# Five projection blocks by Strassen's seven products ahead of the attention, with less filling left for the mixers

## The edit

Five blocks (mqk, hf, hq and the gate blocks g0 and g1) are no longer filling. Each is computed after fk, ahead of the attention, as two column halves of seven half-size products each (Strassen's scheme in Winograd's form): `h` is split in two halves of the contraction and two of the tokens, the weight block likewise. A product is 4 matmuls of 128x128 by 128x512. GpSimd forms the sums and differences of `h` (once) and of the weights (four for each block); ScalarE copies two partial results of each half, VectorE adds up the four results, and SyncE stores them.

The other 64 units remain as filling. The piece of filling becomes a quarter unit (2 matmuls) and the lists are dealt anew; a number in a list was halves and is now quarters. The semaphores of the new steps are older ones that are no longer used.

```diff
-        TRANSPOSED = {3, 6, 7} | set(range(10, 16))
+        SBLOCKS = ["mqk", "hf", "hq", "g0", "g1"]
+        NS = len(SBLOCKS)
+        TBLOCKS = ["fv", "fq", "fk", *SBLOCKS]
...
-        FOX_FIRST, FOX_FILL = 2, ((1, 1), (1, 1, 1))
-        CONV_FILL = [2, 2, 2, 1]
-        ML_FILL, ML_LAST = [1, 2, 1], 3
-        HG_FILL = [8, 1, 1, 1, 1, 1, 1, 1, 0, 1, 1, 3]
+        FOX_FIRST, FOX_FILL = 12, ((1, 1), (1, 1, 1))
+        CONV_FILL = [4, 4, 4, 2]
+        ML_FILL, ML_LAST = [2, 2, 2], 6
+        HG_FILL = [6, 2, 2, 2, 2, 2, 1, 1, 0, 1, 1, 4]
...
-                for k in range(z * KD // 2, (z + 1) * KD // 2):
+                for k in range(z * KD // 4, (z + 1) * KD // 4):
...
+            b11, b12, b21, b22 = (hT[:, 4 * k:4 * k + 4, BW * h:BW * (h + 1)] for k, h in product(range(2), range(2)))
+            g.tensor_tensor(tf3, b22, b12, ALU.subtract).then_inc(s_tform, 1)
...
+            def weight_forms(b):
+                w = slot(("w", 3 + b))
+                a11, a12, a21, a22 = (w[:, 4 * k:4 * k + 4, FF * i:FF * (i + 1)] for i, k in product(range(2), range(2)))
...
+                g.tensor_tensor(wf3, a11, a21, ALU.subtract).then_inc(s_wform, 1)
+                link(g.tensor_tensor(a21, a21, a22, ALU.add))
...
-            for u in range(U_B + 2):
+            for u in range(U_B):
                 project(u)
...
+            def seven_product(x, l, r, first=True):
+                for k in range(4):
+                    mm = t.matmul(bank(x), l[:, k, :], r[:, k, :], start=first and k == 0, stop=(k == 3), skip_group_check=not first)
+                mm.then_inc(s_prod, 1)
...
+                seven_product(x, a11, b11)
+                pe.wait_ge(s_wform, WF0 + 4 * b + 1)
...
+                seven_product(z, cut(wf3), tf3)
...
+                pe.wait_ge(s_copy, CP0 + 2 * g + 1)
+                seven_product(x, a12, b21, first=False)
+                pe.wait_ge(s_wform, WF0 + 4 * b + 3)
...
+                seven_product(y, cut(wf2), tf2)
...
+                pe.wait_ge(s_copy, CP0 + 2 * g + 2)
+                seven_product(x, a21, tf1)
+                pe.wait_ge(s_add, AD0 + 5 * g + 2)
+                seven_product(z, a22, tf4, first=False)
+                pe.wait_ge(s_wform, WF0 + 4 * b + 4)
+                pe.wait_ge(s_add, AD0 + 5 * g + 3)
+                seven_product(x, cut(wf4), b22, first=False)
+
+            for b in range(NS):
+                for c in range(2):
+                    seven(b, c)
...
+            for g in range(2 * NS):
+                x, y, z = (0, 1, 2) if g % 2 == 0 else (1, 0, 2)
...
+                link(v.tensor_tensor(u2s, p1s, bank(y), ALU.add))
+                dve.sem_inc(s_add, 1)
+                link(v.tensor_tensor(u3s, u2s, bank(z), ALU.add))
```

More of the change, by code:

```diff
@@ L159, in layer_kernel @@
         hln = [view(8192, T)] + [hE0] * 3
+        tf1, tf4, tf2, tf3 = (view(at, 4, BW) for at in (12288, 14336, 18432, 20480))
+        wf2, wf3, wf4 = (view(at, 4, FF) for at in (16384, 17408, 22528))
+        p1s, u2s, u3s = (view(at, BW) for at in (25088, 24576, 23552))
         gt = [view(12288 + 512 * j, BW) for j in range(3)]
@@ L220, in layer_kernel @@
         past, over, items = view(12000, NV)[0:NE, :], view(12040, 4)[0:NE, :], view(12048, 3, NV)[0:NE]
-        TBLOCKS = ["fv", "fq", "fk", "mqk", "mv", "mo", "hf", "hq", "hi", "hg"]
+        SBLOCKS = ["mqk", "hf", "hq", "g0", "g1"]
+        NS = len(SBLOCKS)
+        TBLOCKS = ["fv", "fq", "fk", *SBLOCKS]
+        TBLOCKS += [n for n in ("mqk", "mv", "mo", "hf", "hq", "hi", "hg", "g0", "g1", "g2", "g3", "g4", "g5") if n not in SBLOCKS]
         NADA, NLATE = 4, 4 * D // (BW // 2)
@@ L231, in layer_kernel @@
         ADA = (0, 2, 1, 3)
-        TRANSPOSED = {3, 6, 7} | set(range(10, 16))
+        TRANSPOSED = {q for q, n in enumerate(TBLOCKS) if n in ("mqk", "hf", "hq", "g0", "g1", "g2", "g3", "g4", "g5")}
         NU, U_B = 8 * 16, 24
+        U_S = U_B + 8 * NS
         FSTEPS = FH // 2 * NT
-        FOX_FIRST, FOX_FILL = 2, ((1, 1), (1, 1, 1))
-        CONV_FILL = [2, 2, 2, 1]
-        ML_FILL, ML_LAST = [1, 2, 1], 3
-        HG_FILL = [8, 1, 1, 1, 1, 1, 1, 1, 0, 1, 1, 3]
-        FOX_HALVES = FOX_FIRST + FSTEPS // 2 * sum(sum(f) for f in FOX_FILL)
-        assert FOX_HALVES + sum(CONV_FILL) + NT * sum(ML_FILL) + ML_LAST + HH * sum(HG_FILL) == 2 * (NU - U_B - 2)
+        FOX_FIRST, FOX_FILL = 12, ((1, 1), (1, 1, 1))
+        CONV_FILL = [4, 4, 4, 2]
+        ML_FILL, ML_LAST = [2, 2, 2], 6
+        HG_FILL = [6, 2, 2, 2, 2, 2, 1, 1, 0, 1, 1, 4]
+        FOX_QUARTERS = FOX_FIRST + FSTEPS // 2 * sum(sum(f) for f in FOX_FILL)
+        assert FOX_QUARTERS + sum(CONV_FILL) + NT * sum(ML_FILL) + ML_LAST + HH * sum(HG_FILL) == 4 * (NU - U_S)
         fox_place = lambda n: (n // NT, NT - 1 - n % NT)
@@ L245, in layer_kernel, with unit_count @@
         fox_step = [n for n in range(FSTEPS) for _ in range(fox_chunks(n))]
-        U_C = U_B + 2 + FOX_HALVES // 2
-        assert FOX_HALVES % 2 == 0
+        U_C = U_S + FOX_QUARTERS // 4
+        assert FOX_QUARTERS % 4 == 0
+        def unit_count(u):
+            return u if u < U_B else u - 8 * NS
         def unit_bank(u):
-            return u % 2 if U_B + 2 <= u < U_C else u % 3
+            return u % 2 if U_S <= u < U_C else u % 3
         def bank_free(u):
-            if U_B + 2 <= u < U_C:
-                return max(u - 1, U_B + 2)
-            return max(u - 2, U_C) if u >= U_C else u - 2
+            n = unit_count(u)
+            if U_S <= u < U_C:
+                return max(n - 1, U_B)
+            return max(n - 2, unit_count(U_C)) if u >= U_C else n - 2
+        seven_rows = lambda b, c: [8 * b + v for v in (2 * c, 5 + 2 * c, 4 + 2 * c, 1 + 2 * c)]
+        stored = [r for b in range(NS) for c in range(2) for r in seven_rows(b, c)] + list(range(8 * NS, NU - U_B))
+        stored_as = {r: o for o, r in enumerate(stored)}
         slot = lambda b: ada3 if b == ("ada", 3) else ring[:, place[b] % 3]
         flat = lambda v: v.rearrange("p a n -> p (a n)")
-        R_MQK, R_MV, R_MO, R_HF, R_HQ, R_HI, R_HG, R_G = (8 * j for j in range(8))
+        row_of = {n: 8 * (q - 3) for q, n in enumerate(TBLOCKS) if q >= 3}
+        R_MQK, R_MV, R_MO, R_HF, R_HQ, R_HI, R_HG = (row_of[n] for n in ("mqk", "mv", "mo", "hf", "hq", "hi", "hg"))
         early = ExitStack()
@@ L324, in layer_kernel @@
                     e_T, e_red, e_idx, e_lists, e_sc, *e_w[2:], *e_v[2:]]
+        s_tform, TF0 = s_rs, 1
+        s_wform, WF0 = s_vt, 1
+        s_prod, PR0 = s_cond, 1
+        s_copy, CP0 = s_rows, 1
+        s_add, AD0 = s_er, 2
         class Chain:
@@ L349, in block_done @@
                 eng.wait_ge(s_adm, j + 1)
+            elif kind == "w" and 3 <= j < 3 + NS:
+                eng.wait_ge(s_prod, PR0 + 14 * (j - 2))
             elif kind == "w":
-                eng.wait_ge(s_pj, 8 * (j + 1))
+                eng.wait_ge(s_pj, unit_count(8 * j + 7) + 1)
             elif kind == "wb":
@@ L357, in rows_stored @@
         def rows_stored(eng, row, n):
-            for r in range(max(row, row + n - 4), row + n):
-                eng.wait_ge(s_st[r % 4], 16 * (r // 4 + 1))
+            last = {}
+            for r in range(row, row + n):
+                o = stored_as[r]
+                last[o % 4] = max(last.get(o % 4, 0), o // 4 + 1)
+            for slot_, count in sorted(last.items()):
+                eng.wait_ge(s_st[slot_], 16 * count)
         def rms_scale(link, ss, width, out_):
@@ L436, in load_block @@
                 elif kind == "w":
-                    c0 = col[TBLOCKS[j]] if j < 10 else col["gates"] + BW * (j - 10)
+                    name = TBLOCKS[j]
+                    c0 = col[name] if name in col else col["gates"] + BW * int(name[1:])
                     src = w_in[:, c0:c0 + BW].rearrange("(k p) n -> p k n", p=P)
@@ L468, in store_rows, with store_seven, load_free @@
             def store_rows(u):
-                sp.wait_ge(s_ev, u + 1)
+                sp.wait_ge(s_ev, unit_count(u) + 1)
                 sp.dma_start(proj_d[u - U_B], stg[u % 4]).then_inc(s_st[(u - U_B) % 4], 16)
[L472 to L477, removed]
+            def store_seven(g):
+                for n, row in enumerate(seven_rows(g // 2, g % 2)):
+                    if n == 0:
+                        sp.wait_ge(s_copy, CP0 + 2 * g + 2)
+                    else:
+                        sp.wait_ge(s_add, AD0 + 5 * g + 2 + n)
+                    sp.dma_start(proj_d[row], stg[n]).then_inc(s_st[n], 16)
+            def load_free(u):
+                n = nxt
+                while n < len(order) and (order[n - 3][0] == "ada" or (order[n - 3][0] == "w" and 8 * order[n - 3][1] + 7 <= u)):
+                    load_block(n)
+                    n += 1
+                return n
+            nxt = load_free(U_B)
+            for g in range(2 * NS):
+                store_seven(g)
+                if g % 2 == 1:
+                    nxt = load_free(U_B + 4 * g + 4)
```

(144 more changed lines are left out.)

## The computation

```python
proj = h @ w_in                                  # 1024 x 1024 times 1024 x 8208
(fq, fk, fv, ff, mqk, mv, mi, mf, mo, hf, hq, hi, hg, gates) = jnp.split(proj, split_idx, axis=-1)
y_fox = forgetting_attention(rms(fq), rms(fk), fv, logsigmoid(ff))          # 8 heads
y_ml  = sigmoid(mo) * rms(mlstm_chunkwise(silu(conv(mqk)), mv, mi, mf))      # 4 heads, 8 chunks
y_hg  = rms(hgrn2_chunkwise(silu(hq), hf, hi)) * silu(hg)                    # 4 heads
g = sigmoid(gates)
merged = g[0] * (y_fox @ w_branch[0]) + g[1] * (y_ml @ w_branch[1]) + g[2] * (y_hg @ w_branch[2])
x = x + g1 * (merged @ w_out)
x = x + g2 * moe(rms(x))                         # 64 experts, 8 for each token, and a shared one
```

## Where the time went without the edit

| what | value |
|---|---|
| time, median of 3 runs (lowest to highest) | 2549.0 us (2547.95 to 2550.01) |
| the profiled execution's own time, and its span | 2551.14 us, 2549.4 us |
| mean granted clock of TensorE, share of full speed | 0.988 |
| TensorE (PE) busy | 2445.4 us (96%) |
| VectorE (DVE) busy | 1129.9 us (44%) |
| ScalarE (ACT) busy | 491.9 us (19%) |
| GpSimd (POOL) busy | 640.1 us (25%) |
| chain that ended last | PE 85%, DMA 7%, issue 3%, DVE 2% |

### Its profile

The page is one execution under the profiler, slowest core; times in us unless marked ns, Lnnn a source line. Parts: engine busy times, 40 slices in busy tenths (PEclk is TensorE's granted clock), DMA queues, the critical chain, the costliest instruction groups (busy, mean ns, idle before and its releaser), DMA issues.

```text
span 2549.4 us, 32576 instructions
## 1 busy us (share of the span) xinstructions
PE 2445.4 (96%) x8606; PEld 1196.7 (47%) x8607; DVE 1129.9 (44%) x2668; ACT 491.9 (19%) x909; POOL 640.1 (25%) x653
## 2 busy tenths in 40 slices
PE   6999999999989999999999999899999999999995
PEld 3444555555445465565444445344444444344442
DVE  3365444444546555445244666433333333333432
ACT  3311333323311314313111112200000000000000
POOL 0000000000211000000211233654635544644541
PEclk9999999999989999999999999999999999999998
DMA  9122143431634232222334313588979989989993
GB/s 274 43 51 79 64 122 93 123 112 58 190 66 91 80 78 79 87 71 75 123 109 128 108 59 128 214 264 275 312 243 366 340 277 338 360 288 345 370 305 78
DMA packets 122932, 437.50 MB, mean 172 GB/s; under 512 B 22204, under 2 KB 24460, under 8 KB 97120
## 3 DMA queue, kind: packets, MB, share of 16 engines
q1 hardware_dynamic: 78208, 306.91, 34.7%
q0 software_dynamic: 44640, 129.49, 19.1%
HBM read 369.72 MB, written 73.93 MB: 174 GB/s over the span
## 4 chain that ended last, share of the span: by engine, by line
PE 85%; DMA 7%; issue 3%; DVE 2%; ACT 1%; POOL 1%; POOLq 1%; DVEq 0%; SPq 0%; ACTq 0%
PE psum L879 34%; PE psum L1283 14%; PE psum L1333 7%; PE psum L1137 6%; DMA out_x<-mem,put 6%; PE psum L1154 4%; PE psum L1288 3%; PE psum L1094 2%; PE psum L1198 2%; PE psum L973 2%; PE psum L963 2%; PE psum L982 2%; PE psum L1339 1%; PE psum L1221 1%; PE psum L840 1%
## 5 line engine op out<-in xcount | busy, mean ns | idle before, releaser
L879 PE MATMUL psum<-mem 128*128 128x512 f32 x2048 | 912.2, 595 | 2.0 <-ACT mem L1465 2.0
L879 PEld LDWEIGHTS psum<-mem 128*128 128x128 f32 x2048 | 378.2, 191 | 418.2 <-issue 417.2
L1283 PE MATMUL psum<-mem 128*128 x1008 | 446.6, 598 | 11.2 <-issue 7.5
L728 POOL DMA_INDIRECT mem<-h_d,idx x312 | 316.2, 1013 | 283.6 <-DVE idx L2427 168.4
L1283 PEld LDWEIGHTS psum<-mem 128*128 128x128 f32 x1008 | 191.4, 192 | 262.0 <-issue 261.7
L1333 PE MATMUL psum<-mem 128*128 128x512 f32 x504 | 238.0, 604 | 5.0 <-DVE mem L2382 4.1
L2405 DVE TENSOR_TENSOR mem<-mem,psum 128x256 f32<-128x256 f32 x93 | 39.2, 421 | 388.6 <-ACT mem L1722 383.0
L733 POOL DMA_INDIRECT out_x<-mem,put x93 | 142.0, 1526 | 177.4 <-issue 176.8
L1512 ACT ACTIVATE mem<-psum 128x512 f32<-128x512 f32 x128 | 75.8, 595 | 496.4 <-PE psum L879 493.6
L1137 PE MATMUL psum<-mem 128*128 128x512 f32 x384 | 165.0, 592 | 0.0
L1722 ACT ACTIVATE mem<-psum 128x256 f32<-128x256 f32 x93 | 35.6, 383 | 630.8 <-PE psum L1283 496.7
(11 more groups left out here) (380 smaller groups left out, 2376.6 us busy)
## 6 DMA issues: line engine op xcount, KB each, us to landing
mem<-in_exp_w SPq DMA_DIRECT2D x201, 1024.0 KB, 11.0
mem<-in_w_in SPq DMA_DIRECT2D x16, 2048.0 KB, 14.0
proj_d<-mem SPq DMA_DIRECT2D x104, 256.0 KB, 2.0
mem<-in_ada_w POOLq DMA_DIRECT2D x16, 1024.0 KB, 5.8
mem<-proj_d POOLq DMA_DIRECT2D x56, 256.0 KB, 2.9
mem<-proj_d POOLq DMA_DIRECT2D x20, 512.0 KB, 5.2
mem<-in_ada_w SPq DMA_DIRECT2D x4, 2048.0 KB, 19.6
mem<-in_w_branch SPq DMA_DIRECT2D x3, 2048.0 KB, 8.1
```

Source lines behind the costliest of these rows:

```text
L728: g.indirect_dma_start(x[:, 2 * P * n:2 * P * (n + 1)], None, h2_q, bass.IndirectOffsetOnAxis(ap=idx[:, p, j, n:n + 1], axis=0), bounds_ch ...
L879: mm = t.matmul(bank(unit_bank(u)), l, r, start=(k == 0), stop=(k == KD - 1))
L1283: return t.matmul(bank(4 + j), xgT[r][:, k, P * j:P * (j + 1)], up_piece(h, r, k), start=(k == 0), stop=(k == KD - 1))
```

## Expected

The prediction took TensorE to bound the kernel where the change acts. Its terms summed as 2549 - 36 + 48 + 12 + 8 + 15 = 2596 us; it predicted 2594 us, between 2560 and 2622.

## Measured

New time over old: 1.0316, so slower.

| | before | after |
|---|---|---|
| median (lowest to highest) | 2548.8 us (2546.5 to 2553.8), 8 runs | 2630.7 us (2625.3 to 2632.6), 8 runs |
| ratio after to before, 95% interval | | 1.0316 (1.0304 to 1.0327) |
| profiled execution: own time, span | 2551.1, 2549.4 us | 2627.3, 2625.6 us |
| TensorE busy, mean granted clock | 2445.4 us, 0.988 | 2430.2 us, 0.974 |

From the page after, the head, the tenths of TensorE (40 slices of 65.6 us), and the two groups that now hold the projection, where the earlier trace rows had one. The columns of a group are line, engine, operation, operands and count, then busy time and mean ns of one, then the idle time before them and what ended most of it.

A forecast was written before the change was run, and what follows sets the result against it.

The forecast's parts named there:

- Seven products in place of eight save 35.6 us, without notable waits: In the projection on TensorE, one eighth off 40 units saves 5 units, 35.6 us, as each product outlasts the work it covers.
- TensorE waits 16 us at each of three boundaries, and 12 us more at the heads' later steps: Third mixer: shorter filling uncovers the 37 us chain between heads, 48 us, and costs 3 us a head later, 12 us.
- 8 us in the second mixer's chunks and 5 at its start: Second mixer: 3.6 us less filling costs about 1 us a chunk, 8 us, plus 5 us of waits at the start.
- 10 us in the attention: Attention: with half its filling, TensorE was estimated to have 10 us of waits.
- It could end at 2537 us if the heads' chain shrank: Third mixer's heads: fewer ScalarE copies shorten the chain, 8 us a boundary left, other stages hide theirs; faster had chance 0.1.

## Review

### Why the prediction was wrong

The prediction had the direction right (slower, 0.86) and the place of the main cost, but not the size: 2594 us (its own sum gave 2596) with a range up to 2622, against 2630.7 measured. Two terms failed: the waits in the third mixer's heads were put too low, and GpSimd's work for the seven products was put at nothing.

**The main cause of the outcome is the filling that was taken from the third mixer's heads.** The kernel before, with nothing changed but that filling comes in quarter units and each head has 24 of them in place of 20 half units (the 16 units left over are computed at the attention's start), took 2630.5 us, 79 us more than before. TensorE has its program in order. Ahead of the next head's first level matmul it needs operands that come at the end of a chain over VectorE, a load, ScalarE and VectorE, about 37 us long; before, filling covered it, now 18 us of filling stand there. A shorter chain with the same filling shows it from the other side: with ScalarE's gate ahead of the wait for loaded rows the changed kernel took 2604.0 us, 27 us less, and TensorE's wait at a boundary fell from 17.1 to 7.7 us as the chain shrank by 9.4 us.

Point by point:

- *Seven products in place of eight save 35.6 us, without notable waits.* The products themselves did: 240.8 us for 40 units, 34 us less than 40 ordinary units at the 6.87 us that a unit takes in one unbroken run (41 of them in 281.8 us). What was missed lies ahead of them. GpSimd forms the sums of `h` while VectorE still normalises the last keys, and VectorE's short instructions stood still beside it (4.4 us in place of 0.17); TensorE waited 10.5 us for those keys, and the products started at 255.4 us, against 242.4 us with those forms and the first block's weight forms left out. With all the blocks computed in the ordinary way and the same dealing the kernel took 2650.8 us; so the seven products were worth 20 us, not 36, about what 34 less 13 comes to. The sum has no term for GpSimd's work, and the prediction does not ask who else works at that moment.
- *TensorE waits 16 us at each of three boundaries, and 12 us more at the heads' later steps: 60 us.* This is the term that failed most in size: with the heads' filling alone changed the kernel took 79 us more. The waits at the boundaries were 17.1, 17.7 and 17.1 us, near the forecast (its own figures, a chain of 37.4 us less 17.8 us of filling and 2 us of transposes, give 17.6 and not 16). The later steps cost more: 56.7 us before the level matmuls in all, of which 52 are the boundaries, and 5.4 and 6.8 us at the ends of the heads, 17 in place of 12 us. On top comes the clock, which the sum left out altogether. The windows of the changed kernel show it (length, then busy time and count of the engines, then the granted clock): the filling after a boundary, the wait, the level matmuls behind it, and what follows:

```profile
1044.40:1055.00 10.60, 10.50 (x26) 4.41 (x24) 0.00 (x0) 5.65 (x6) 1.11 (x2) 1.00 0.35 99
1055.00:1072.00 17.00, 0.00 (x0) 0.00 (x0) 12.20 (x20) 10.39 (x10) 0.00 (x0) 0.60 0.04 15
1072.00:1075.60 3.60, 3.58 (x17) 3.58 (x18) 1.17 (x2) 1.06 (x1) 0.00 (x0) 0.52 0.00 0
1075.60:1090.00 14.40, 14.40 (x63) 8.66 (x63) 11.09 (x15) 2.99 (x4) 0.00 (x0) 1.00 0.47 165
```

  After 17 us of idling the granted clock is 0.52, close to the lower of the two levels (1.2 of 2.4 GHz), and 16 level matmuls take 3.68 us where those of the next level take 1.95. By the trace the heads took 81.8 us longer than their removed filling explains at 7.05 us a unit (its price in the heads before); the waits make 68.9 us of that. About 6 of the other 13 are such slow work: the level matmuls behind the three boundaries took 3.68, 3.78 and 3.64 us in place of 1.95, and one piece of filling 4.46 in place of 3.60. About 3 are the unit price, since filling that is taken out of the same number of pieces saves only the 6.87 us of an unbroken run for each unit; what the last few are was not followed up. The filling's 0.451 us a record, 0.441 before, is mostly not the clock: its pieces are shorter, and all but one piece of 8 records took the 3.60 us of before. The profile before shows the clock's drop too, 0.83 from 700 to 750 us around a wait of 10.6 us.
- *8 us in the second mixer's chunks and 5 at its start.* By the same reckoning 13.4 us were lost there and in the convolution, though the 5 us at the start did not come: that wait fell from 10.6 to 6.7 us, and the chunks' waits for VectorE were 11.8 us.
- *10 us in the attention.* By the same reckoning 8.6 us were lost there, with half the filling a step, but the sum's 10 us were waits, and TensorE waited only 3.5 us for VectorE. About 3 us are the unit price, as in the heads. So the number came near partly by luck.
- *It could end at 2537 us if the heads' chain shrank.* It did not shrink: VectorE's idle time before a head was 16.3 us before the change and 16.0 us after it. The chain's length does not come from the copies of filling on ScalarE but from the load and the order of ScalarE's own steps.

So the forecast of 45 us and the 82 measured differ by some 20 us in the heads (by the trace 9 of waits, 6 of slower clock and some 7 of smaller effects) and some 16 us in the saving (about 13 of GpSimd's forms).

### What to carry to other kernels

Work that is dealt as filling has a value that depends on where it stands: a unit moved from a place where it covers a chain to the front saves nothing and uncovers the chain, so an arithmetic saving must first pay for the filling that it removes, and the filling that stays belongs at the longest chain (here the head boundary, which kept 18 of its 38 us; a dealing of the same filling with more of it there was not run). Before dealing anew, shorten the chain: the reordered gate was worth more (27 us) than the seven products (20 us). Price a wait with the slow work after it (here about 2 us behind each wait of 17), and price helper work on GpSimd by what VectorE does at that moment.

### What the runs showed of the hardware that was not expected

Short instructions of VectorE with two inputs in SBUF take as long as the addition on GpSimd that runs beside them. The timeline of the changed kernel ahead of the seven products (L399 to L401 are steps on 128x8 elements):

```profile
203.90 4.50 POOL L617 TENSOR_TENSOR mem<-mem 128x2048 f32<-128x2048 f32 x1 [79.24 <-PE psum L1018]
204.03 4.38 DVE L400 SCALAR_TENSOR_TENSOR newton<-newton 128x8 f32<-128x8 f32 x1
...
208.36 4.50 POOL L618 TENSOR_TENSOR mem<-mem 128x2048 f32<-128x2048 f32 x1
208.46 4.43 DVE L401 SCALAR_TENSOR_TENSOR newton<-newton 128x8 f32<-128x8 f32 x1
...
212.92 0.17 DVE L399 TENSOR_TENSOR newton<-newton 128x8 f32<-128x8 f32 x1
213.04 4.50 POOL L620 TENSOR_TENSOR mem<-mem 128x2048 f32<-128x2048 f32 x1 [0.18 <-POOL mem L618]
213.12 4.45 DVE L400 SCALAR_TENSOR_TENSOR newton<-newton 128x8 f32<-128x8 f32 x1
```

An instruction that takes 0.17 us between two additions takes 4.4 us beside one, and ends with it. Not every instruction stood still. A reduction, which has one input, took its usual 0.69 us in the middle of an addition of 4.84 us (in a kernel that computes each form of `h` twice, and so has more of these additions); but the two one-input TENSOR_SCALAR steps behind it did stand still, 3.65 and 2.26 us in place of 0.17:

```profile
237.82 4.84 POOL L626 TENSOR_TENSOR mem<-mem 128x2048 f32<-128x2048 f32 x1
238.32 0.69 DVE L2056 TENSOR_REDUCE stat<-mem 128x8 f32<-128x512 f32 x1
239.04 3.65 DVE L396 TENSOR_SCALAR newton<-stat 128x8 f32<-128x8 f32 x1
242.62 2.33 POOL L634 TENSOR_TENSOR mem<-mem 128x1024 f32<-128x1024 f32 x1
242.72 2.26 DVE L397 TENSOR_SCALAR newton<-newton 128x8 int32<-128x8 int32 x1
```

And an addition of the seven products with one of its two inputs in PSUM ran in 0.69 us within one of 2.35 us (the changed kernel):

```profile
294.32 2.35 POOL L635 TENSOR_TENSOR mem<-mem 128x1024 f32<-128x1024 f32 x1 [2.15 <-PE psum L1023]
294.36 0.69 DVE L2065 TENSOR_TENSOR mem<-mem,psum 128x512 f32<-128x512 f32 x1 [13.12 <-PE psum L1023]
```

The Trainium skill has a rule for this in "SBUF — State Buffer", section "SBUF: two separate sides": VectorE and GpSimd share a pair of ports by an exclusive lock, which the one that starts first holds for its whole instruction; VectorE needs it for two SBUF inputs (against a GpSimd instruction that reads SBUF) or in a two-port performance mode. These traces agree for two SBUF inputs, with 4.4 us in place of 0.17 us; whether the TENSOR_SCALAR steps ran in such a mode no run here shows.
